# The tail of a mixture-of-experts layer: output rows of fifteen experts finished while the last expert runs, its own rows added as a difference

**Trace summary.** One profiled execution on the slowest core, in us unless ns is written; L12 is line 12 of the kernel. 1 busy time (PEld: TensorE's weight loads), 2 busy tenths in 40 slices (PEclk: granted clock), 3 DMA queues, 4 the chain that ended last, 5 costly groups with the idle time before them and its releaser, 6 DMA issues.

```text
span 1429.4 us, 24234 instructions
## 1 busy us (share of the span) xinstructions
PE 1349.8 (94%) x11054; PEld 630.1 (44%) x11054; DVE 420.9 (29%) x787; ACT 232.6 (16%) x398; POOL 124.0 (9%) x76
## 2 busy tenths in 40 slices
PE   5999998889869999999999999999999999999992
PEld 3777776557723333333333333333333333333330
DVE  4555575523563030311303032130302303031014
ACT  6425653213400101000010000001000010100002
POOL 1313431201010000000000000000000000000000
PEclk9999999999889999999999999999999999999996
DMA  9631104586599999999999999999999999999974
GB/s 364 192 115 60 59 30 153 206 311 269 193 344 412 420 403 401 420 404 420 401 418 404 401 420 402 421 401 411 410 400 421 402 421 402 403 420 412 420 305 156
DMA packets 91507, 479.82 MB, mean 336 GB/s; under 512 B 11534, under 2 KB 13834, under 8 KB 42252
## 3 DMA queue, kind: packets, MB, share of 16 engines
q1 hardware_dynamic: 82466, 458.79, 79.5%
q0 software_dynamic: 3072, 10.49, 3.0%
q10 hardware_dynamic: 5866, 8.99, 1.9%
HBM read 464.59 MB, written 13.64 MB: 335 GB/s over the span
## 4 chain that ended last, share of the span: by engine, by line
PE 89%; DMA 4%; DVE 4%; ACT 1%; SPq 1%; issue 1%; POOL 0%; ACTq 0%; POOLq 0%; DVEq 0%
PE bank L1164 46%; PE bank L1183 15%; PE bank L1188 8%; PE bank L363 5%; PE bank L365 5%; PE bank L364 5%; DMA raw<-in_w_out 2%; DMA raw<-in_ada_w 1%; PE bank L841 1%; PE bank L786 1%; PE bank L946 1%; SPq L290 1%; PE bank L1094 0%; DVE arena L1682 0%; DVE arena L1677 0%
## 5 line engine op out<-in xcount | busy, mean ns | idle before, releaser
L1164 PE MATMUL bank<-late,xs_t 128*32 128x512 f32 x3312 | 359.8, 592 | 0.0
L1164 PEld LDWEIGHTS bank<-late,xs_t 128*32 128x32 f32 x3312 | 130.4, 110 | 225.0 <-issue 225.0
L1644 DVE TENSOR_TENSOR arena<-bank,rows 16x512 f32<-16x512 f32 x32 | 21.9, 684 | 466.3 <-ACT rows L741 465.8
L1164 PE MATMUL bank<-arena,xs_t 128*32 128x512 f32 x1440 | 157.7, 592 | 0.0
L1164 PE MATMUL bank<-raw,xs_t 128*32 128x512 f32 x1392 | 152.9, 592 | 1.0 <-issue 1.0
L1183 PE MATMUL bank<-late,arena 128*32 128x512 f32 x1152 | 138.8, 592 | 0.0
L1632 DVE SCALAR_TENSOR_TENSOR arena<-bank,arena 128x512 f32<-128x512 f32 x48 | 33.1, 744 | 323.1 <-PE bank L1164 323.1
L730 ACT ACTIVATE arena<-bank 128x512 f32<-128x512 f32 x48 | 25.2, 598 | 626.5 <-PE bank L1164 626.5
L1758 POOL DMA_INDIRECT f_rows<-arena,slot_tok x16 | 22.8, 1425 | 939.3 <-ACT arena L743 879.8
L1164 PEld LDWEIGHTS bank<-arena,xs_t 128*32 128x32 f32 x1440 | 56.7, 110 | 97.9 <-issue 97.9
L1164 PEld LDWEIGHTS bank<-raw,xs_t 128*32 128x32 f32 x1392 | 54.7, 110 | 95.2 <-issue 95.2
(11 more groups left out here) (254 smaller groups left out, 1238.7 us busy)
## 6 DMA issues: line engine op xcount, KB each, us to landing
late<-in_exp_gate SPq DMA_DIRECT2D x74, 1024.0 KB, 24.6
late<-in_exp_down SPq DMA_DIRECT2D x74, 1024.0 KB, 26.4
late<-in_exp_up SPq DMA_DIRECT2D x64, 1024.0 KB, 25.8
raw<-in_exp_up SPq DMA_DIRECT2D x34, 1024.0 KB, 26.1
arena<-in_exp_up SPq DMA_DIRECT2D x30, 1024.0 KB, 23.6
arena<-in_exp_gate SPq DMA_DIRECT2D x30, 1024.0 KB, 28.0
raw<-in_exp_down SPq DMA_DIRECT2D x30, 1024.0 KB, 26.5
raw<-in_exp_gate SPq DMA_DIRECT2D x24, 1024.0 KB, 18.9
```

Source lines behind the costliest of these rows:

```text
L1164: last = mm(psum[banks[s]][32 * i:32 * i + 32, :], xs_t[:, at:at + 32], w[:, i * 512:(i + 1) * 512], start=(k == 0), stop=(k == KT - 1))
L1644: tt(ye[CAP_L:SLOTS, hf * 512:(hf + 1) * 512], own[at, :], yc[at, :], ALU.add).then_inc(ye_rd, 1)
```

**Starting point.**

| what | value |
|---|---|
| time, median of 3 runs | 1433.63 us (1432.68 to 1434.38) |
| profiled execution: its own time, its span | 1431.31 us, 1429.4 us |
| TensorE (PE) busy | 1349.8 us, 94% |
| VectorE (DVE) busy | 420.9 us, 29% |
| ScalarE (ACT) busy | 232.6 us, 16% |
| GpSimd (POOL) busy | 124.0 us, 9% |
| DMA queue of the weights (q1) | 458.79 MB, 79.5% of 16 engines |
| chain that ended last | PE 89%, DMA 4%, DVE 4% |
| one addition of two 16x512 blocks on VectorE (line 1644) | 684 ns |

**Computes.**

```python
def _expert_choice_ffn(h, router_w, wg, wu, wd):
    bsz, n, _ = h.shape
    cap = EC_CAPACITY_FACTOR * n // N_EXPERTS          # 64 latent, 16 context tokens for each expert
    probs = jax.nn.softmax((h @ router_w).astype(jnp.float32), axis=-1)
    gate, idx = lax.top_k(jnp.swapaxes(probs, 1, 2), cap)
    b_idx = jnp.arange(bsz)[:, None, None]
    xs = h[b_idx, idx]
    hid = jax.nn.silu(jnp.einsum('becd,edf->becf', xs, wg)) * jnp.einsum('becd,edf->becf', xs, wu)
    ye = jnp.einsum('becf,efd->becd', hid, wd) * gate[..., None].astype(h.dtype)
    return jnp.zeros_like(h).at[b_idx, idx].add(ye)

# in _block:
    f = _expert_choice_ffn(h, lp['router_w'], lp['exp_w_gate'], lp['exp_w_up'], lp['exp_w_down'])
    x = x + g2 * _rms_norm(f, lp['norm_ffn_post'])
```

**Modification.** Before the last expert's down product is done, the sum of the other fifteen is read back and finished: five tiles are read after the fifteenth scatter, ScalarE sums their squares, GpSimd makes the gate products in place, VectorE the output rows, and they are written out. For the last expert's 80 tokens GpSimd also gathers the rows of `f_rows` (`f_sel`). Their stored part `f_stored` (the gated, normalised sum of fifteen) is made from them, the last expert's result is added to `f_sel`, and the difference between the new normalised row and the stored one is added to the outputs in memory by two indirect DMAs, one of 64 latent and one of 16 context rows. The order of the weights and of TensorE becomes gate(15), down(14), up(15), down(15). The last up product releases its banks strip by strip, and the last down product takes the latent rows of all eight chunks first, then the context rows.

```diff
...
-    for e in range(NEXP - 2):
+    for e in range(NEXP - 1):
         order += one("g", e + 1) + one("d", e) + one("u", e + 1)
-    return order + one("g", NEXP - 1) + one("u", NEXP - 1) + one("d", NEXP - 2) + one("d", NEXP - 1)
+    return order + one("d", NEXP - 1)
...
-    facc = region(10240, TILES, D)
+    facc = [late[:, 0, 0:D], late[:, 0, D:], late[:, 2, 0:D], late[:, 2, D:], region(5120, D)]
+    f_sel, f_stored, f_gated = late[:, 3, 0:D], late[:, 3, D:], late[:, 5, 0:D]
...
-        sync.wait_ge(f_add, 16 * NEXP)
+        sync.wait_ge(f_add, 16 * LAST)
+        sync.wait_ge(xg_rd, LAST)
         for t in range(TILES):
-            sync.dma_start(facc[:, t, :], f_rows[t * P:(t + 1) * P, :]).then_inc(f_in[t], 16)
-
+            sync.dma_start(facc[t], f_rows[t * P:(t + 1) * P, :]).then_inc(f_in[t], 16)
         for t in range(TILES):
             sync.wait_ge(fin_y, t + 1)
-            sync.dma_start(y_lat[t * P:(t + 1) * P, :] if t < 4 else y_ctx, region(5120, TILES, D)[:, t, :]).then_inc(out_y, 16)
+            sync.dma_start(y_lat[t * P:(t + 1) * P, :] if t < 4 else y_ctx, facc[t]).then_inc(out_y, 16)
...
+        sync.wait_ge(f_add, 16 * (LAST + 2))
...
-        silu(LAST)
-        result(LAST - 1)
-        result(LAST)
-
-        act.wait_ge(yc_ev, 2 * NEXP)
+
+        act.wait_ge(yc_ev, 2 * LAST)
         nc.scalar.activation(sm[:, S_O:S_O + 1], sm[:, S_O:S_O + 1], ACT.Sqrt).then_inc(act_step, 1)
 
         for t in range(TILES):
             act.wait_ge(f_in[t], 16)
             if t:
                 act.wait_ge(fin_sq, t)
-            else:
-                act.wait_ge(x1_sq, TILES)
-            nc.scalar.activation(region(15360, D), facc[:, t, :], ACT.Square, accum_out=sm[:, S_FIN + t:S_FIN + t + 1]).then_inc(fin_sq, 1)
+            nc.scalar.activation(ye, facc[t], ACT.Square, accum_out=sm[:, S_FIN + t:S_FIN + t + 1]).then_inc(fin_sq, 1)
             root(S_FIN + t, 1)
 
+
+        stored = slice(0, SLOTS)
+        act.wait_ge(xg_in, 16 * (NEXP + 1))
+        act.wait_ge(fin_sq, TILES)
+        nc.scalar.activation(ye[stored, :], f_sel[stored, :], ACT.Square, accum_out=sm[stored, S_FIN + 5:S_FIN + 6]).then_inc(fin_sq, 1)
+        root(S_FIN + 5, 1, stored)
+        act.wait_ge(ye_rd, 4 * LAST + 2)
+        act.wait_ge(root_out, roots[0])
+        nc.scalar.mul(f_stored[stored, :], f_stored[stored, :], sm[stored, S_FIN + 5:S_FIN + 6]).then_inc(st_rd, 1)
+
+        own = psum[D_BANKS[1]]
+        for i, part in enumerate((slice(0, CAP_L), slice(CAP_L, SLOTS))):
+            at = S_FIN + TILES + 1 + i
+            if i:
+                expert_used(act, "d", LAST)
+                for hf in range(2):
+                    nc.scalar.copy(yc[32 * hf:32 * hf + CAP_C, :], own[64 + 32 * hf:64 + 32 * hf + CAP_C, :]).then_inc(yc_ev, 1)
+            act.wait_ge(ye_rd, 4 * LAST + i + 3)
+            act.wait_ge(fin_sq, TILES + 1 + i)
+            nc.scalar.activation(ye[part, :], f_sel[part, :], ACT.Square, accum_out=sm[part, at:at + 1]).then_inc(fin_sq, 1)
+            root(at, 1, part)
...
+        def last_up():
+
+            pe.wait_ge(hid_rd, 3 * LAST)
+            for k in range(KT):
+                w = expert_landed(pe, CHUNK_AT["u", LAST, k])
+                for n, s in enumerate(LAST_STRIPS):
+                    at = XS_AT[LAST % 2] + k * SLOTS + 32 * s
+                    for i in range(4):
+                        last = mm(psum[U_BANKS[s]][32 * i:32 * i + 32, :], xs_t[:, at:at + 32], w[:, i * 512:(i + 1) * 512],
+                                  start=(k == 0), stop=(k == KT - 1))
+                    if k == KT - 1:
+                        last.then_inc(x_used, 1)
+                if k < KT - 3:
+                    last.then_inc(x_used, 1)
+
...
+        def last_down():
+
+            pe.wait_ge(ye_rd, 4 * LAST)
+            pe.wait_ge(ht_rd, 3 * LAST + 2)
+            w = []
+            for c in range(8):
+                w.append(expert_landed(pe, CHUNK_AT["d", LAST, c]).rearrange("p (j n) -> p j n", j=2))
+                last = down_lat(LAST, c, w[c])
+            last.then_inc(x_used, 1)
+            pe.wait_ge(ht_rd, 3 * LAST + 3)
+            for c in range(8):
+                last = down_ctx(LAST, c, w[c])
+            last.then_inc(x_used, 7)
...
-        for e in range(LAST - 1):
+        for e in range(LAST):
             gate_up("g", e + 1)
             down(e)
-            gate_up("u", e + 1)
-        gate_up("g", LAST)
-        gate_up("u", LAST)
-        down(LAST - 1)
-        down(LAST)
+            if e + 1 < LAST:
+                gate_up("u", e + 1)
+        last_up()
+        last_down()
...
+        def last_hidden(n):
+
+            s = LAST_STRIPS[n]
+            dve.wait_ge(x_used, CHUNK_AT["u", LAST, KT - 3 + n] + 1)
+            dve.wait_ge(sl_ev, 3 * NEXP)
+            h = hid[:, s, :].rearrange("s (j r) -> s j r", j=16)
+            stt(h, by_row(psum[U_BANKS[s]][:, :]), gates[:, GATE_AT[s] + LAST:GATE_AT[s] + LAST + 1], h,
+                ALU.mult, ALU.mult).then_inc(hid_rd, 1)
+            dve.wait_ge(hid_rd, 3 * LAST + n + 1)
+            nc.vector.transpose(hidT[s], hid[:, s, :]).then_inc(ht_rd, 1)
...
-        hidden(LAST)
         result(LAST - 1)
-        result(LAST)
-
-        fg = region(5120, TILES, D)
-
-        def by_gate(t):
-
-            dve.wait_ge(f_in[t], 16)
-            step(tt(fg[:, t, :], facc[:, t, :], g2_row[t // 4], ALU.mult))
-
-        def out_row(t):
-
-            dve.wait_ge(root_out, roots[1] + t + 1)
-            stt(fg[:, t, :], fg[:, t, :], sm[:, S_FIN + t:S_FIN + t + 1], x1[:, t, :], ALU.mult, ALU.add).then_inc(fin_y, 1)
-
-        by_gate(0)
+
+        def out_row(n, f, g, x, part, op):
+
+            at = S_FIN + n
+            dve.wait_ge(fin_sq, n + 1)
+            rstd_start(sm[part, at:at + 1], sm[part, at:at + 1], D)
+            roots[1] += 1
+            dve.wait_ge(root_out, roots[1])
+            stt(f, g, sm[part, at:at + 1], x, ALU.mult, op).then_inc(fin_y, 1)
+
+        for n in range(3):
+            last_hidden(n)
         for t in range(TILES):
-            dve.wait_ge(fin_sq, t + 1)
-            rstd_start(sm[:, S_FIN + t:S_FIN + t + 1], sm[:, S_FIN + t:S_FIN + t + 1], D)
-            if t + 1 < TILES:
-                by_gate(t + 1)
-            out_row(t)
+            dve.wait_ge(f_gt, t + 1)
+            out_row(t, facc[t], facc[t], x1[:, t, :], slice(0, P), ALU.add)
+
+        lat, own = (psum[b] for b in D_BANKS)
+        c, l = slice(CAP_L, SLOTS), slice(0, CAP_L)
+        cols = [slice(0, 512), slice(512, D)]
+        dve.wait_ge(fin_sq, TILES + 1)
+        rstd_start(sm[0:SLOTS, S_FIN + 5:S_FIN + 6], sm[0:SLOTS, S_FIN + 5:S_FIN + 6], D)
+        roots[1] += 1
+        dve.wait_ge(ye_rd, 4 * LAST + 2)
+        dve.wait_ge(x_used, CHUNK_AT["d", LAST, 0] + 1)
+        for hf in range(2):
+            last = tt(f_sel[l, cols[hf]], lat[64 * hf:64 * hf + 64, :], f_sel[l, cols[hf]], ALU.add)
+        last.then_inc(ye_rd, 1)
+        dve.wait_ge(ye_rd, 4 * LAST + 3)
+        step(tt(f_gated[l, :], f_sel[l, :], g2_row[0][l, :], ALU.mult))
+        dve.wait_ge(st_rd, 1)
+        out_row(TILES + 1, f_sel[l, :], f_gated[l, :], f_stored[l, :], l, ALU.subtract)
+        expert_used(dve, "d", LAST)
+        for hf in range(2):
+            last = tt(f_sel[c, cols[hf]], own[32 * hf:32 * hf + CAP_C, :], f_sel[c, cols[hf]], ALU.add)
+        step(last)
+        for hf in range(2):
+            dve.wait_ge(yc_ev, 2 * LAST + hf + 1)
+            last = tt(f_sel[c, cols[hf]], f_sel[c, cols[hf]], yc[32 * hf:32 * hf + CAP_C, :], ALU.add)
+        last.then_inc(ye_rd, 1)
+        dve.wait_ge(ye_rd, 4 * LAST + 4)
+        step(tt(f_gated[c, :], f_sel[c, :], g2_row[1][c, :], ALU.mult))
+        out_row(TILES + 2, f_sel[c, :], f_gated[c, :], f_stored[c, :], c, ALU.subtract)
...
-        for e in range(NEXP):
+        for e in range(LAST):
             if e + 2 < NEXP:
                 gather_rows(e + 2)
             scatter_rows(e)
+
+        own_slots = bass.IndirectOffsetOnAxis(ap=slot_tok[0:SLOTS, LAST:LAST + 1], axis=0)
+        expert_used(pool, "u", LAST)
+        pool.wait_ge(f_add, 16 * LAST)
+        nc.gpsimd.indirect_dma_start(f_sel[0:SLOTS, :], None, f_rows[:, :], own_slots).then_inc(xg_in, 16)
+        for t in range(TILES):
+            pool.wait_ge(fin_sq, t + 1)
+            nc.gpsimd.tensor_tensor(facc[t], facc[t], g2_row[t // 4], ALU.mult).then_inc(f_gt, 1)
+        pool.wait_ge(f_gt, TILES)
+        pool.wait_ge(xg_in, 16 * (NEXP + 1))
+        for g, part in ((1, slice(CAP_L, SLOTS)), (0, slice(0, CAP_L))):
+            nc.gpsimd.tensor_tensor(f_stored[part, :], f_sel[part, :], g2_row[g][part, :], ALU.mult).then_inc(ye_rd, 1)
+        pool.wait_ge(out_y, 16 * TILES)
+        pool.wait_ge(fin_y, TILES + 1)
+        nc.gpsimd.indirect_dma_start(
+            y_lat[:, :], bass.IndirectOffsetOnAxis(ap=slot_tok[0:CAP_L, LAST:LAST + 1], axis=0), f_sel[0:CAP_L, :], None,
```

(58 more changed lines are left out.)

**Outcome.** The kernel now needs 0.54% more time.

| | time, median | against before |
|---|---|---|
| before | 1433.98 us (1432.68 to 1435.66, 6 runs) | |
| after | 1440.92 us (1439.78 to 1444.52, 6 runs) | ratio 1.0054, interval 1.0040 to 1.0067 |

The account below looks back on a forecast made before the run. TensorE bounds the expert stage unchanged, so only the tail counts: first read 1391.5, tiles to 1411.9, stored products 1416.6, latent 1421.1, context 1427.0, scatter 1431.9, 2.5 us past the old span. Predicted 1436.1 us, between 1430.5 and 1441.0.

Parts of the forecast that it names:

- What bounds the tail: After the last up product: the five tiles are not done when TensorE ends near 1403, so their chain ends last.
- The landing of the first read: Start of the tile chain: reads queue behind weights streaming until about 1390.5, so the first lands near 1391.5.
- The loop: Five tiles over ScalarE, GpSimd and VectorE: a closed ring of 4.2 us each, fifth product ending near 1411.9.
- The stored rows: Behind the tiles on GpSimd: two more products of 2.35 us, to 1416.6, both awaited before VectorE adds the latent rows.
- The last rows and the scatter: End of the kernel: latent rows to 1421.1, context rows to 1427.0, the context scatter landing 4.9 us later at 1431.9.
- The sum: Whole tail: the last scatter lands at 1431.9, which is 2.5 us past the old span of 1429.4.
- The way to the other side: Tile reads do not wait for the last weights: first lands near 1385, all 6.5 us forward, kernel takes 1429.5 us.

**Why the prediction was half right: the chain was named, its start was forecast too early.**

The main cause, outright: the kernel is slower because the five reads of the fifteen experts' sum stand in SyncE's DMA queue behind the last weights, and all that finishes the kernel hangs on them. The first read took 25.15 us and landed at 1397.9, when 7.5 us of TensorE's work were left. With nothing but those five reads moved to ScalarE's queue the first tile was there at 1377.4 (17 us earlier, counted from the end of the last up product), and the kernel took 1423.4 us instead of 1440.9, 9.7 us less than the kernel before in the same series of runs (1433.2). The second cause is the loop behind them: 4.14 us a tile, in which GpSimd's product is 2.4. With VectorE making those products the kernel took 1434.1 us.

- **What bounds the tail.** The forecast was that the tiles would not be finished when TensorE ends, and that one chain from the first read over ScalarE, GpSimd and VectorE would end last. That held: TensorE ended at 1405.4, and the latent rows were added at 1423.8. TensorE's own end was forecast 2 us later than before and came 3.2 us later, counted from the end of the product ahead of the last down product: a pause of 1.3 us, 1.1 us of waits for weights and 0.8 more in the product itself. It cost nothing, as the chain was 18 us behind it.
- **The landing of the first read.** This is the step that failed, in its size. It was put at 1391.5, 11.1 us after the end of the product ahead of the last down product, on the ground that the weights of the kernel before ended at 1390.5. It came at 1397.9, 16.3 us after that point, 5.2 us more. The mechanism was right: the last weights moved until 1396.2, and the read landed 1.7 us later. The end of the weights was wrong, in three parts. It was read off the kernel before too early by 1.6 us: the packets of its weights end at 1392.1, 11.7 us after that point and not 10.1. With the new order alone, in which the fifteenth scatter runs during the last up product, they ended 12.6 us after it, 0.9 more. After the change they ended 14.6 us after it, 2.0 more, which come with the reads and the gather; in three other kernels with the reads in the same queue it was 13.4 to 14.5. The remaining 0.7 us are between the last weights and the landing, put at 1.0 and measured 1.7. Which of the reads and the gather takes the 2.0 us was not tried. The gather has at least a part by the rates: while its rows moved, from 1386 to 1390, the queue of the weights moved 141 and 166 GB/s instead of 213.
- **The loop.** Forecast 4.2 us a tile, closed because VectorE asks for the root only after GpSimd's product; measured 4.14. From the landing to the end of the fifth product it is 20.2 us, forecast 20.4. With the root asked for earlier the kernel took 1439.2, only 1.7 us less, because VectorE's output row then met GpSimd's next product and took 3.32 us instead of 1.28.
- **The stored rows.** Forecast 4.7 us for two products in front of the latent rows; measured 5.6, as the second took 3.21 us beside VectorE's fifth output row, which itself took 2.84. Made ahead of the tiles, they took 3.6 us off that stretch of the profile.
- **The last rows and the scatter.** Forecast 10.4 us from the adding of the latent rows to the last output row, and 4.9 for the scatter; measured 10.6 and 5.0.
- **The sum.** The tail, counted from the end of the product ahead of the last down product, grew from 49.0 to 57.8 us, 8.8 where 2.5 were forecast: 5.2 of the 6.3 too many are the landing, 0.9 the stored products. The medians differ by 6.9, since the stages ahead start at another time in each execution, by up to 5.5 us in eight profiles, and the profile of before was one of the quicker ones (1431.3 against a median of 1434.0).
- **The way to the other side.** It was that the reads would not wait for the last weights. In the queue of the weights they did wait: half of their packets moved early, between 1379.7 and 1391, but the other half only from 1394.6 on, and a tile is usable only when both are there. In ScalarE's queue the first tile did not wait, and the kernel took 1423.4 us, less than the 1429.5 that this case gave.

The Trainium skill, "DMA: Bandwidth & Descriptors", section "Queues, rings and completion order", has each DMA engine take turns between the queues and take one queue's descriptors in order. The runs agree: the first read took 25.15 us behind the weights of the same queue and 8 us in the other one, and TensorE's waits for weights rose from 1.1 to 5.9 us as the reads took their turns.

**What to carry to other kernels.**

Work that is moved forward into a stream of weights starts when its data lands, and in the weights' own queue that is after the last weight: give such reads a queue of their own, and look at what they then displace. That the DMA engines are half idle does not help a read whose other half stands behind the weights. When a chain over three engines is built to hide behind the fourth, write down who waits for whom for two rounds; one wait in the wrong place makes a pipeline a loop. Read the end of a transfer from its last packet and not from a window in which little moves, take it from a kernel with the same traffic beside it, or widen the range by what the new traffic can add.

**What the runs showed of the hardware that was not expected.**

- VectorE and GpSimd, each with two inputs in on-chip memory, do not run side by side. A 128x1024 output row on VectorE took 1.28 us alone, 3.32 us when it started 0.1 us after a GpSimd product of 2.35, and 2.84 us when it started 0.6 us after one; each ended about 1.1 us after the product. The other way round GpSimd's product of 2.35 us took 3.21. The Trainium skill, "SBUF — State Buffer", section "SBUF: two separate sides", calls the pair of ports that the two share an exclusive lock, held for the whole instruction, for a VectorE operation with two SBUF inputs against one of GpSimd that reads SBUF. The traces agree, and it is what made the earlier root worth 1.7 us and not 6.5.
- TensorE's clock fell behind a pause of 4.0 us between two products at full speed (2.4 GHz). With the new order alone it was 1.00 during the pause, 0.54 and 0.61 in the 4 us behind it (0.50, the lower level of 1.2 GHz, in most of them), and 1.00 again after that, for 1.9 us lost. Pauses of 1.3 us, and of up to 2.4 us where TensorE waited for weights with the reads in ScalarE's queue, left it at 1.00.
- In the last 12 to 16 us of the weights their packets move at about half of the rate that they had until then. Where nothing else moved, the share of the DMA engines' time was 0.48 to 0.54 (201 to 229 GB/s), against 1.00 (about 420 GB/s) earlier. It was so before and after the change. Where the reads stood in the same queue, half of their packets moved in that stretch and the other half only as the weights ended. The runs do not say why a part of the weights' traffic ends earlier.
